# A two-layer encoder with a mixture of experts: the router's chain, the first loads, a layer's last pair of experts and the last norm rewritten

**Profile.** The page is one execution under the profiler, slowest core; times in us unless marked ns, Lnnn a source line. Parts: engine busy times, 40 slices in busy tenths (PEclk is TensorE's granted clock), DMA queues, the critical chain, the costliest instruction groups (busy, mean ns, idle before and its releaser), DMA issues.

```text
span 1200.9 us, 13867 instructions
## 1 busy us (share of the span) xinstructions
PE 1118.0 (93%) x4982; PEld 500.6 (42%) x4982; DVE 224.9 (19%) x586; ACT 232.6 (19%) x533; POOL 113.2 (9%) x303
## 2 busy tenths in 40 slices
PE   7999989999999988888899999899999998888886
PEld 5776543333333322333387755333333333223332
DVE  2765450000000000000122335400000000000002
ACT  2144141111111111111112232311121111111111
POOL 0002111100011000000000000200001000000000
PEclk9999999999999999999999999999999999999999
DMA  7974579999999999999997364899999999999994
GB/s 267 376 280 180 220 297 412 427 422 427 428 428 429 428 428 428 427 428 427 423 368 307 105 228 167 320 412 428 413 428 430 428 428 428 428 427 428 428 428 187
DMA packets 48873, 444.31 MB, mean 370 GB/s; under 512 B 9596, under 2 KB 14776, under 8 KB 17080
## 3 DMA queue, kind: packets, MB, share of 16 engines
q1 hardware_dynamic: 47608, 441.60, 88.7%
q10 hardware_dynamic: 1216, 2.04, 0.5%
HBM read 442.53 MB, written 1.09 MB: 369 GB/s over the span
## 4 chain that ended last, share of the span: by engine, by line
PE 65%; DMA 29%; DVE 4%; ACT 1%; issue 1%; SPq 0%; DVEq 0%; POOL 0%; POOLq 0%; ACTq 0%
PE PS L1463 23%; DMA places<-in_moe_w_up 17%; PE PS L1472 13%; DMA places<-in_moe_w_gate 11%; PE PS L1216 7%; PE PS L1479 7%; PE PS L1348 5%; PE PS L1220 4%; PE PS L1228 1%; PE PS L1303 1%; DMA acts<-in_consts 1%; PE PS L1332 1%; PE PS L1434 1%; PE PS L1498 1%; DVE bias L848 1%
## 5 line engine op out<-in xcount | busy, mean ns | idle before, releaser
L1463 PE MATMUL PS<-places,mix 128*64 128x512 f32 x1984 | 440.7, 594 | 48.8 <-DMA places<-in_moe_w_up 33.6
L1463 PEld LDWEIGHTS PS<-places,mix 128*64 128x64 f32 x1984 | 142.1, 137 | 341.2 <-issue 281.8
L1472 PE MATMUL PS<-places,gain_att 128*64 128x512 f32 x992 | 223.1, 602 | 3.6 <-ACT gain_att L757 3.6
L743 ACT ACTIVATE mix<-acts (+3 forms) x152 | 86.2, 567 | 232.6 <-PE PS L1463 213.9
L1472 PEld LDWEIGHTS PS<-places,gain_att 128*64 128x64 f32 x992 | 69.2, 138 | 135.8 <-issue 131.8
L1479 PE MATMUL PS<-mix 128*128 128x512 f32 x256 | 123.5, 605 | 1.7 <-ACT mix L759 1.7
L1125 DVE TENSOR_TENSOR mix<-PS,mix 128x512 f32<-128x512 f32 x32 | 22.1, 692 | 462.4 <-PE PS L1463 452.0
L1216 PE MATMUL PS<-acts,places 128*128 128x256 f32 x448 | 103.1, 384 | 0.0
L1216 PEld LDWEIGHTS PS<-acts,places 128*128 128x128 f32 x448 | 83.3, 190 | 14.3 <-issue 3.1
L555 POOL TENSOR_SCALAR mix<-drop 128x64 f32<-128x64 f32 x128 | 72.0, 579 | 0.0
L520 POOL TENSOR_TENSOR sm<-sm 128x1 f32<-128x1 f32 x32 | 6.2, 193 | 685.7 <-PE PS L1505 685.6
(11 more groups left out here) (194 smaller groups left out, 604.5 us busy)
## 6 DMA issues: line engine op xcount, KB each, us to landing
places<-in_moe_w_gate SPq DMA_DIRECT2D x56, 2048.0 KB, 25.0
places<-in_moe_w_down SPq DMA_DIRECT2D x54, 2048.0 KB, 32.2
places<-in_moe_w_up SPq DMA_DIRECT2D x52, 2048.0 KB, 30.3
places<-in_moe_w_gate SPq DMA_DIRECT2D x16, 1024.0 KB, 10.9
places<-in_moe_w_up SPq DMA_DIRECT2D x16, 1024.0 KB, 7.2
places<-in_moe_w_down SPq DMA_DIRECT2D x16, 1024.0 KB, 9.3
places<-in_c_w_in SPq DMA_DIRECT2D x12, 1024.0 KB, 20.1
places<-in_ab_w_in SPq DMA_DIRECT2D x8, 1024.0 KB, 13.6
```

Source lines behind the costliest of these rows:

```text
L743: act.activation(dst[:, blocks, 0:SLOTS], src[:, blocks, 0:SLOTS], ACT.Copy).then_inc(s_xg[l], 1)
L1463: last = mm(PS[e * SLOTS:(e + 1) * SLOTS, 2 + part, :], xg[:, k, e * SLOTS:(e + 1) * SLOTS], w[e][:, kk, :], start=(k == 0), stop=(k == NK ...
L1472: last = mm(PS[e * SLOTS:(e + 1) * SLOTS, 6 + b, :], hidT[:, k, e * SLOTS:(e + 1) * SLOTS], w[e][:, 512 * b:512 * b + 512], start=(k == 0) ...
```

**Old kernel.**

| what | before |
|---|---|
| profiled execution | 1203.03 us, span 1200.9 us, mean granted clock 0.995 |
| TensorE (PE) busy | 1118.0 us (93%) |
| VectorE (DVE) / ScalarE (ACT) / GpSimd (POOL) busy | 224.9 / 232.6 / 113.2 us |
| DMA | 444.31 MB, mean 370 GB/s; 427 to 430 GB/s in most slices of the experts' stretches |
| chain that ended last | PE 65%, DMA 29%, DVE 4%, ACT 1%, issue 1% |

**Task.**

```python
# x (1, 256, 1024) f32, two layers; everything is float32
for l in range(2):
    xn = rms_norm(h, ln_mix[l])
    h = h + (diff_sparse_mixer if l == 0 else chunk_band_mixer)(xn, ...)
    xn = rms_norm(h, ln_ffn[l])
    # router: top-1 of 4 groups, top-2 of the group's 8 experts
    g_logits = xn @ w_rg + b_rg
    e_logits = (xn @ w_re + b_re) of the chosen group
    combine  = p_group * top-2 weights        # (256, 32)
    for e in range(32):                       # D_EXPERT = 512
        y = y + combine[:, e:e+1] * ((silu(xn @ w_gate[e]) * (xn @ w_up[e])) @ w_down[e])
    h = h + y
return rms_norm(h, ln_final)
```

**Change tried.**

- First loads: the transposed input and the first chunk of weights come in four quarters instead of two halves; the constants are loaded ahead of the second chunk and of `h`. Eight matmuls on zeros run on TensorE at the start. ScalarE runs one copy before its first wait for data. The matmul that spreads the norm's factors along the rows and the bias rows come later among the projections.
- Router: `gained` is gone. The transposes read `h`, the gain is multiplied into the router's weights by GpSimd, and `rescaled` multiplies `h` by norm factor and gain in one instruction.
- To the experts: only two of the four banks of tile 1 are gathered before the first pair; the others are gathered ahead of the first pair's chunks 1 and 2. ScalarE copies tile 1's ranges from PSUM to `xg` itself (`first_ranges`); VectorE's copies of the gathered tile come after those, and its `ranks` before them.
- Last pair of a layer: the scatters of the pair before stand between the gate and up chunks, product, transposes and copies go in halves, the pick's transposes stand between down chunks, and the last two down chunks run all of columns 0 to 511 first. The final scatters go in the order 0, 2, 1, 3.
- Last norm: squares of four quarters of 512 columns, GpSimd adds them, and the four quarters are scaled two on VectorE, two on ScalarE.

```diff
-FIRST_COPIES = NK // PER_BANK * COPIES
+FIRST_COPIES = 1 + NK // PER_BANK * (COPIES - 1)
 Y_BANK = (0, 1, 4, 5)
+LAST_ADDED = (0, 2, 1, 3)
...
-                for half in range(2):
-                    ks = slice(half * NK // 2, (half + 1) * NK // 2)
-                    sp.dma_start(x_raw[:, ks], x_turned[:, ks]).then_inc(s_xt[half], 16)
-                    sp.dma_start(rows[:, ks], in_v[0][ORDER[0][0], :, ks]).then_inc(s_half0 if half else s_place[0][0], 16)
+                for j in range(4):
+                    ks = slice(2 * j, 2 * j + 2)
+                    sp.dma_start(x_raw[:, ks], x_turned[:, ks]).then_inc(s_xt[j], 16)
+                    sp.dma_start(rows[:, ks], in_v[0][ORDER[0][0], :, ks]).then_inc(s_row0[j] if j < 3 else s_place[0][0], 16)
+                sp.dma_start(kon[:, :], consts).then_inc(s_kon, 16)
+                w_in(0, 1)
                 for t in range(NT):
                     sp.dma_start(h[:, t, :], x[0, t * P:(t + 1) * P, :]).then_inc(s_x[t], 16)
-                w_in(0, 1)
-                sp.dma_start(kon[:, :], consts).then_inc(s_kon, 16)
                 w_in(0, 2)
                 w_in(0, 3)
...
-                sp.wait_ge(s_xn, 3 * l + 3)
-                chunk(l, KEPT, KEPT, OUT_CHUNKS + 1 + IN_BIAS)
                 sp.wait_ge(s_ss, 2 * (2 * l + 1) + 2)
                 chunk(l, KEPT, KEPT, OUT_CHUNKS)
+                sp.wait_ge(s_xn, NT * l + 2)
+                chunk(l, KEPT, KEPT, OUT_CHUNKS + 1 + IN_BIAS)
...
+                pool.wait_ge(s_gcol, 16)
+                pool.wait_ge(s_wr[l], 32)
+                pool.tensor_tensor(wr[:, :, :], wr[:, :, :], gain_col[:, (DEPTH + l) * NK:(DEPTH + l + 1) * NK].unsqueeze(2)
+                                   .broadcast_to((P, NK, ROUTES)), ALU.mult).then_inc(s_wrg, 1)
...
+                pool.wait_ge(s_ss, 2 * DEPTH * NT + 1 + t)
+                pool.tensor_scalar(ssq_eps[:, t:t + 1], ssq[:, 2 * t:2 * t + 1], EPS, None, ALU.add).then_inc(s_ms, 1)
+                pool.wait_ge(s_ms, 2 * DEPTH * NT + 2 * t + 1)
+                pool.wait_ge(s_ss, 2 * DEPTH * NT + 3 + t)
+                pool.tensor_tensor(ssq_eps[:, t:t + 1], ssq[:, 2 * t + 1:2 * t + 2], ssq_eps[:, t:t + 1], ALU.add).then_inc(s_ms, 1)
+                pool.wait_ge(s_ms, 2 * DEPTH * NT + 2 * t + 2)
+                pool.tensor_tensor(rstd[:, t:t + 1], ssq_eps[:, t:t + 1], half[:, 0:1], ALU.pow).then_inc(s_rs, 1)
...
+            act.wait_ge(s_half, 1)
+            act.activation(sm[:, 127:128], half[:, 0:1], ACT.Copy)
...
+                def first_ranges(to0, first1, to1, second1):
+
+                    def dst(at_col, ks):
+                        return mix[:, bass.ds(at_col, NK * AREA)].rearrange("p (b n) -> p b n", b=NK)[:, ks, 0:SLOTS]
+
+                    def sorted0(start, ks):
+                        return acts[:, bass.ds(start + NT * D, NK * SEQ)].rearrange("p (b n) -> p b n", b=NK)[:, ks, 0:SLOTS]
+
+                    act.wait_ge(s_xa, NK // PER_BANK * (l + 1))
+                    act.activation(xg[:, :, 0:SLOTS], sorted_x[0].rearrange("p (b n) -> p b n", b=NK)[:, :, 0:SLOTS], ACT.Copy)\
+                        .then_inc(s_xg[l], 1)
+                    for b in range(NK // PER_BANK):
+                        ks = slice(b * PER_BANK, (b + 1) * PER_BANK)
+                        bank = PS[:, GATHER_BANK[1][b]]
+                        act.wait_ge(s_g, NK * l + NK // PER_BANK + b + 1)
+                        act.wait_ge(s_xg[l], 3 * b + 1)
+                        act.activation(dst(to0, ks), bank.rearrange("p (b n) -> p b n", b=PER_BANK)[:, :, 0:SLOTS], ACT.Copy).then_inc(s_xg[l], 1)
+                        act.wait_ge(s_xg[l], 3 * b + 2)
+                        act.activation(dst(SLOTS, ks), sorted0(first1, ks), ACT.Copy).then_inc(s_xg[l], 1)
+                        act.wait_ge(s_xg[l], 3 * b + 3)
+                        for kk in range(PER_BANK):
+                            ins = act.activation(mix[:, bass.ds(to1 + (b * PER_BANK + kk) * AREA + SLOTS, SLOTS)],
+                                                 bank[:, bass.ds(second1 + kk * SEQ, SLOTS)], ACT.Copy)
+                        ins.then_inc(s_xg[l], 1)
...
+                to0, first1 = entry_of(0, 0, 1), entry_of(0, 1, 0)
                 for b in range(NK // PER_BANK):
                     gathered_copy(b)
+                exps_of(1)
+                to1 = entry_of(0, 1, 1)
                 counts_copy(1)
-                act.wait_ge(s_base, 3 * l + 2)
-                early = [[0 if (j, e) == (0, 0) else entry_of(0, e, j) for j in range(2)] for e in range(AT_ONCE)]
                 act.wait_ge(s_base, 3 * l + 3)
-                entries = [early[0] + [0], early[1] + [entry_of(0, 1, 2)]]
-                exps_of(1)
-                for b in range(NK // PER_BANK):
-                    act.wait_ge(s_xd, NK // PER_BANK * l + b + 1)
-                    if b == 0:
-                        act.wait_ge(s_xa, NK // PER_BANK * (l + 1))
-                    ranges(entries, b * COPIES, slice(b * PER_BANK, (b + 1) * PER_BANK), b == 0)
+                second1 = act.value_load(tables[0:1, 2, 1:2], min_val=0, max_val=P)
+                first_ranges(to0, first1, to1, second1)
+                act.activation(sm[:, 126:127], half[:, 0:1], ACT.Silu)
                 act.wait_ge(s_go[l], 1)
                 experts(0, first=True)
                 for n in range(1, ROUND):
@@ -785,9 +835,21 @@
                     experts(i + ROUND)
                 for n in range(LAST, 0, -1):
                     experts(trips - n, final=(n == 1))
-                for t in range(NT):
-                    act.wait_ge(s_add[l], 2 * (t + 1))
-                    squares(2 * l + 2, t, junk[t])
...
+            for q in (0, 2, 1, 3):
+                t, cols = q // 2, slice(512 * (q % 2), 512 * (q % 2) + 512)
+                act.wait_ge(s_add[DEPTH - 1], (0, 2, 1, 3).index(q) + 1)
+                act.activation(junk[t][:, cols], h[:, t, cols], ACT.Square, scale=D ** -0.5, accum_out=ssq[:, q:q + 1]).then_inc(s_ss, 1)
+            for n, (t, b) in enumerate(((0, 1), (1, 0))):
+                cols = slice(512 * b, 512 * b + 512)
+                act.wait_ge(s_hgain, 4 + n + 1)
+                act.wait_ge(s_rs, 2 * 2 * DEPTH + t + 1)
+                act.activation(xn[:, t, cols], xn[:, t, cols], ACT.Copy, scale=rstd[:, t:t + 1]).then_inc(s_xua, 1)
+            act.wait_ge(s_xua, NK // 2 + 2)
+            act.dma_start(out[0, P:2 * P, 0:512], xn[:, 1, 0:512]).then_inc(s_final, 16)
...
-            def gained(l, t, b):
-
-                dve.wait_ge(s_h, 4 * l + 2 * t + b + 1)
-                if t == 0 and b == 0:
-                    dve.wait_ge(s_gain, 16 * (l + 1))
-                cols = slice(512 * b, 512 * b + 512)
-                ins = dve.tensor_tensor(xn[:, t, cols], h[:, t, cols], gain[:, cols], ALU.mult)
-                if b or t:
-                    ins.then_inc(s_xn, 1)
-
             def rescaled(l, t):

-                dve.wait_ge(s_turn, 4 * (l + 1) + 2 * t + 2)
+                dve.wait_ge(s_h, 4 * l + 2 * t + 2)
                 dve.wait_ge(s_rs, 2 * (2 * l + 1) + t + 1)
-                dve.tensor_scalar(xn[:, t], xn[:, t], rstd[:, t:t + 1], None, ALU.mult)
+                dve.wait_ge(s_gain, 16 * (l + 1))
+                dve.scalar_tensor_tensor(xn[:, t], h[:, t], rstd[:, t:t + 1], gain, ALU.mult, ALU.mult).then_inc(s_xn, 1)

             rsm_view = lambda o, n: rsm[:, o:o + NT * n].rearrange("p (t n) -> p t n", n=n)
...
+                dve.wait_ge(s_xg[l], 3 * b + 4)
...
+            dve.memset(drop0[:, :], 0.0).then_inc(s_blank, 1)
...
-                gained(l, 0, 0)
                 residual(l, 1)
-                gained(l, 0, 1)
                 residual(l, 2)
                 turn_copy(l + 1, 0)
-                gained(l, 1, 0)
                 rescaled(l, 0)
                 link(dve.memset(chose_before[:, :, EXPERTS:EXPERTS + 1], 0.0))
                 route(l, 0)
                 turn_copy(l + 1, 1)
                 residual(l, 3)
-                gained(l, 1, 1)
                 picks(l, 0)
                 rescaled(l, 1)
                 route(l, 1)
                 picks(l, 1)
+                ranks(l)
                 for b in range(NK // PER_BANK):
                     gathered_copy(l, b)
-                ranks(l)
-
-                def experts(i):
+                passes(l)
...
+            dve.wait_ge(s_gain, 16 * (DEPTH + 1))
             for t in range(NT):
-                for b in range(2):
-                    scaled(2 * DEPTH, t, slice(512 * b, 512 * b + 512))
+                cols = slice(512 * (1 - t), 512 * (1 - t) + 512)
+                dve.tensor_tensor(xn[:, t, cols], h[:, t, cols], gain[:, cols], ALU.mult).then_inc(s_hgain, 1)
+                scaled(2 * DEPTH, t, slice(512 * t, 512 * t + 512))
...
+                        if l == 0 and pos == 0 and half == 0 and k % 2 == 0:
+                            first_there(k // 2)
...
```

(114 more changed lines are left out.)

55 lines of the change are left out of this document (36 added, 19 removed).

**Outcome.** About level: a run takes 0.29% less time than it did.

The kernel after takes 1200.21 us (median of 9 runs, 1199.12 to 1203.59), the kernel before beside it 1203.03 us. The ratio is 0.9971, 95% interval 0.9958 to 0.9985: faster by 1.8 to 5.1 us, outside the forecast range of 1184.5 to 1195.5 us. Measured again with 10 runs beside other runs of before, the ratio is 0.9962 (0.9943 to 0.9980).

What follows compares the result with a forecast made beforehand. Behind each router the expert-weight stream was taken as the bound. Start 3.5, refill 1.3 + 0.7, last pairs 3.0 + 3.3 and last norm 1.5 sum to 13.3 us: 1202.6 to 1189.3 us, range 1184.5 to 1195.5 us.

Steps and rivals of the forecast that it cites:

- Start: First loads and first tile: quarters and the new order bring the first stages some 3.5 us forward, and the mixer follows.
- an earlier refill: Behind the router: splitting the gather frees the first place sooner; refill about 1.3 us earlier, 0.7 us in layer 1.
- the gain's removal: Router chain: the gain leaves it (0.7 us), but ScalarE's squares and longer rescaling fill that time; nothing counted.
- Last pair: Layer ends: scatters move into the wait on weights, halves shorten the hand-over, ye's copy hides; 3.0 and 3.3 us.
- Last norm: End of kernel: half a square instead of a whole one, one scaling in place of the 1.42 us pair; 1.5 us.
- The rival: Split gather: TensorE waits on ScalarE's copies, clock stays low, stream restarts 3 us later per layer; 1206 us; slower 0.02.

**Why the prediction was wrong.**

The direction and the reading of the bound were right: behind each router the kernel waits for the stream of expert weights. The sum was not, 13.3 us against 2.8 us, since most of its terms were read at a place that doesn't decide. The main cause of the small gain: between the profiles of before and after only the new last pair moved the end, by 2.3 us at the end of layer 0 and 2.1 us at that of layer 1. Of these 4.4 us, 0.9 us were lost again in layer 1's stream and 0.9 us behind the last scatters, which leaves the 2.5 us by which the spans differ. The kernel before with the new last pair alone took 0.9945 of the time before (0.9923 to 0.9966), the whole change 0.9971 (0.9958 to 0.9985), and 0.9962 (0.9943 to 0.9980) when measured again. In a second profile of the kernel after the start had gained 1.1 us more, and kept it to the end.

- **Start, forecast 3.5 us, measured 0 in the first profile of the kernel after and 1.1 us in the second.** This was the largest wrong term. The first tile did start earlier (4.63 instead of 6.77 us), but the last piece of its data landed at 11.07 us, where before it had landed at 9.20 us, so TensorE stood idle from 7.9 to 9.8 us; then its granted clock was 0.67 and 0.50 from 10 to 14 us, and 44 matmuls took 11.16 us (9.73 us in the second profile, without the fall). Layer 0's gather began at 157.35 us against 157.34 us, and at 156.25 us in the second profile. In three more profiles of variants that load in quarters the clock did not fall there, and the transposes behind the first tiles began 1.2 to 1.4 us earlier than before (28.45 us): the fall in the first profile is one of five. With the two pieces in halves again the gather began at 157.16 us and the time was the same: the first tile began at 7.08 us and its matmuls ran at 634 ns instead of 379 ns, at half the clock, until about 12 us. Of what the forecast hoped to win, 2 us were the clock too: before, the first tile's 32 matmuls took 8.86 us and not 6.9 us because they ran at 631 to 763 ns until about 10 us. The forecast read the idle time in front of TensorE and not the landing of the last piece, which came 1.87 us later: the last of eight pieces was issued at 4.02 us, the last of four at 2.12 us, and both took 7.1 us to land. The Trainium skill ("DMA: Bandwidth & Descriptors", Bandwidth) asks for transfers of 1 MiB or more for three quarters of the peak rate, in a table of transfers issued by GpSimd; these are of 256 and 512 KB and issued by SyncE, and what separates them here is the time of issue. Where the clock did not fall, TensorE then waited 0.5 to 0.7 us for a load of biases, which ScalarE's queue issues behind its work on the last quarter (landed at 23.29 us in the second profile).
- **Router, forecast 2.0 us from an earlier refill, measured 0.** The mechanism was told rightly for layer 0: TensorE has no gap there, and the refill did begin 1.55 us earlier (162.94 against 164.49 us). The wrong step was to book that lead as time. The stream starves a second time, from 184 to 190 us, until the first pair's down chunks free places for the next load of gate weights, issued at 186.37 us against 186.13 us. By 190 us both kernels had moved the same 52.3 MB, and the last load of the layer landed at 588.40 against 588.35 us. In layer 1 the gather began 2.30 us earlier, the refill 2.39 us and that next load 2.25 us, so nothing was added there either. Moving one copy of ScalarE ahead of four others in the first pair, so that down starts earlier, issued the load at 182.02 us and landed the layer's last one at 584.95 us; the time was 0.9923 of before (0.9907 to 0.9940). Of these 4.35 us, 1.38 us are the copy's, 1.28 us a start without a fall of the clock and 1.69 us a first down without one. Undoing the split of the gather left the time the same within 1 us and started down 0.6 us sooner behind the gather. The forecast had called the term one of the first place coming free; it is a term of the last wait of the stretch.
- **Router, forecast nothing from the gain's removal:** right. From the transposes behind the first tiles to layer 0's gather it is 128.82 us after and 128.89 us before.
- **Layer 1's stream** has no term in the forecast. It came to its gather 2.30 us earlier, what layer 0's last pair had won, and ended its stream 1.41 us earlier. The loss is behind the first pair, where the same loads took 404.7 us, from that next load of gate weights to the last landing, against 403.8 us before. Why is open; eight profiles have 401.8 to 403.9 us for the same loads in layer 0. In layer 1 the clock fell in the gather (0.84 and 0.50 from 750 to 754 us) and not in the first pair's down, where it had fallen before (0.71 and 0.50 from 774 to 778 us).
- **Last pair, forecast 6.3 us, measured 4.4 us** (2.3 + 2.1). The mechanism was right, the size was off: the last two down chunks can't start before the stream's last load has landed. Down began 2.44 us earlier in layer 0, at 584.03 us, but its second half began at 588.54 us, when that load was there, 1.45 us earlier than before (586.47 us and half of 7.04 us). The other 0.84 us are the wait for the copy of `ye` ahead of the last scatters, which is gone. The forecast took the last up load for the end of the stream; two down loads follow it, and the last one landed 9.8 us behind it in layer 0 before.
- **Last norm, forecast 1.5 us gained, measured 0.9 us lost.** From the first of the last scatters to the end it is 11.85 us, against 10.91 us. With the norm of before put back, and only the new order of the sums kept, it is 11.53 us. So the order costs 0.6 us, since tile 0's squares wait for three sums instead of two, and the norm by quarters 0.3 us: it halves ScalarE's and VectorE's pieces, but adds a small GpSimd step (0.73 and 0.49 us) for each tile. That these steps are the 0.3 us is read from the timeline, not tested alone.
- **The rival** (TensorE waits for ScalarE bank by bank, the clock stays low into the first chunks, 1206 us) had half its mechanism right, in layer 1: the clock was low into the first expert chunk, which took 2.42 us where the next took 1.87 us. TensorE had no wait between gather and chunks, and its price, 3 us a layer, was far too high.

What the clock has to do with the small gain is only partly settled. The profile of before has three falls, from about 157, 180 and 774 us; the first of after has four while TensorE works, from about 10, 157, 181 and 751 us, the second three, from about 156, 180 and 750 us. Both profiles of after have one more behind the last matmul, where it costs nothing, so the mean clock of a run doesn't give the price of its falls. It was 0.991 to 0.993 in nine runs of the kernel after and 0.992 to 0.995 in eleven of before; in the repeat the two groups overlap (medians 0.993 and 0.994). Which part of the change would bring more falls was not tried, nor were the matmuls on zeros taken out alone.

**What to carry to other kernels.**

In a kernel that waits for a stream, find the last place where the stream starves and the last load that lands; only what moves one of them, or shortens the work behind the last landing, is time. A refill that begins earlier is a lead, and it is worth nothing if the next free place is not earlier too: compare the bytes moved at both ends of the stretch. Look for the copy that stands in front of the matmuls which free the places; here one reordered copy was worth at least as much as the whole change.

**What the runs showed of the hardware.**

- TensorE's granted clock drops from 2.4 to 1.2 GHz for a few microseconds at a time (0.67 and 0.50 from 10 to 14 us), and not at the same place in every run of one program. In the kernel after it fell at about 11 us in one profile, behind 1.9 us of idle time, and not in the next, whose idle time there was 1.76 us. One fall in the first pair's down made 32 matmuls take 8.78 us instead of 7.09 us, 1.7 us. The Trainium skill ("TensorE: Matmul & The Clock Gate", Part 1) says that "the default state is throttled, and activity releases the throttle"; the traces agree, since each fall told of here, near 11, 158, 181 and 751 us, came with or right behind stretches in which TensorE was partly idle, and since the first matmuls of the kernel before, behind 6.8 us without work, take 631 to 763 ns where later ones take 379 ns.
- At the start of a run the granted clock that the profile shows is not what TensorE ran at. It reads 1.00 from the first us on in all eight profiles, but a matmul of 256 columns takes 631 ns until about 10 us in the kernel before and 634 ns until about 12 us with the loads in halves, as long as where 0.50 is granted, and 379 ns behind that. Durations tell the clock there.
- Eight matmuls on zeros ran from 1.05 to 4.83 us. The full rate came sooner with them than in the kernel before, where work followed at once; they were not tried alone. With loads in quarters the first tile's matmuls came down to 379 ns at about 6.2 us in the second profile of the kernel after, at about 7.2 us in the first. They did not hold it: in the first it fell at about 11 us all the same, and with loads in halves, 2.24 us of waiting behind them, the first tile began slow.
- Small loads issued one behind the other are late by their issue: 0.47 us apart, the last of eight was issued 1.90 us behind the last of four and landed 1.87 us behind it.
- The stream itself is not even. For the same loads, from the first gate load of pair 2 to layer 0's last landing, eight profiles have 401.8 to 403.9 us.
